# Output pairs of three attentions turned by plain transposes, their halves added by VectorE

## The chip, the cores and the metric

The kernel runs on one core of a Trainium2 chip. The metric is the device time of one execution in microseconds (us). Engines are TensorE (PE, and PEld for its weight loads), VectorE (DVE), ScalarE (ACT), GpSimd (POOL) and SyncE (SP, which here only issues transfers). Each runs its own instructions in order and waits for the others by semaphores.

## The reference

A transformer encoder of two layers, 1024 tokens of width 1024. In each layer a projection gives the inputs of four groups of heads (A to D), four heads each, with values of 64 columns. Three of them matter here:

```
A: o = softmax(q k^T * scale) v       grouped heads, two share k and v
B: o = softmax((qn kn^T + qr kr^T) * scale) v    low-rank keys and values
D: o = softmax(q k^T * scale + bias) v           over an 8 x 16 neighbourhood
```

C is a difference of two softmaxes. The outputs of all heads stand side by side (1024 x 1024), are normed, projected and added to x; an MLP follows. All is in fp32.

## The kernel before

Matmuls of the attentions take fp32r operands. So that the result is exact to about fp32, the probabilities are split in a high part (rounded by ScalarE) and a low part (what is left, by VectorE), and the values `v` are a tile of 128 columns: 64 of the high part and 64 of the low part of the same head.

One stage computes A and B (`attention_stage`, tag `ab`), one C (`difference_stage`), one D (`window_stage`), in this order, in each layer. A map is one head. A map has eight tiles of 128 queries (`NT` = 8), n counts the tiles of all maps, and two neighbouring tiles are a pair, g = n // 2. A and B have eight maps, 64 tiles and 32 pairs; D has four maps, 32 tiles and 16 pairs. In A and B each tile sees all 1024 keys, in D two or three tiles of keys.

The order on each engine is written out by hand, as a software pipeline over n:

- TensorE: `scores(n+2)` into PSUM (n+4 in D, where it comes after the transposes), `turn(n)` (the probabilities transposed, 8 transposes a tile in A and B, 2 or 3 in D), one half of `values` of the pair before (`ot` = v^T p^T, 128 x 256 for a pair, its 128 rows being the high and the low columns of v), and at each even n from 4 on `finish(n // 2 - 2)`.
- ScalarE: the exponential of a tile ahead with its sum (`exponential`, L1176; its last part is an accumulator read), the high part of the turned probabilities (L1158, L1584), and after odd tiles `lift`, which copies `ot` from PSUM to SBUF (L1166, L1590).
- VectorE: `maximum` of a tile ahead (L1204, L1617), the low part (`split` L1218 in A and B, `low` L1623 in D), and once a map, after an odd tile, `divide`.
- GpSimd: in A and B, sums and differences of blocks of the MLP's weights (L1730 to L1737), which use other columns of `mix` as working space; SyncE loads and stores these blocks.

`finish(g)` turns the pair back to tokens in rows and adds the halves in one step: a matmul for each of the two tiles with `ot` as the weights and the 128 x 64 matrix `fold` (two identities of 64 above each other) as the moving operand. It writes 64 columns for each tile into `o_ps`, which holds all eight tiles of a map:

```
last = nc.tensor.matmul(o_ps[:, i + j, :], ot[:, g % 2, j * P:(j + 1) * P],
                        fold[:, :], start=True, stop=True)
```

`divide(m)` takes the reciprocal of the eight sums of the map, waits until its four pairs are folded, multiplies `o_ps` with it and writes 64 columns of `mix`, the array of outputs. At the first pair of a later map `finish` waits until that division is done (`map_done`). C has a `finish` and a `divide` of the same form. Each stage ends at a barrier of all engines.

Of the kernel before, what the change touches and what calls it, by code (L numbers as in the profile page):

```python
# [23 lines left out]
ALU = mybir.AluOpType  # L24
ACT = mybir.ActivationFunctionType
AX_X = mybir.AxisListType.X
# [3 lines left out]
P = 128  # L30
SEQ, D, DEPTH = 1024, 1024, 2
NT = SEQ // P
KT = D // P
HALF = 512
HD = 64
# [100 lines left out]
def build(nc, a, out):  # L136
    with ExitStack() as ctx:
        S = Sems(ctx, nc)
# [9 lines left out]
        def ps(c, name, shape, dt=F32):  # L148
            return c.enter_context(nc.psum_tensor(f"{name}{next(names)}", shape, dt))
# [7 lines left out]
        ident = sb(ctx, "ident", [P, P])  # L157
# [862 lines left out]
        def attention_stage(tag, mem, prob_mem, maps, tiles, mix_cols, mix, fetch=None, values_landed=0, pool_work=None):  # L1020
# [15 lines left out]
            with ExitStack() as c, nc.Block() as block:  # L1036
# [6 lines left out]
                s_ps = ps(c, f"s_ps_{tag}", [P, 2, 2 * HALF])  # L1043
                t_ps = ps(c, f"t_ps_{tag}", [P, 2, HALF])
                ot_ps = ps(c, f"ot_ps_{tag}", [P, HALF])
                o_ps = ps(c, f"o_ps_{tag}", [P, NT, HD])

                if fetch is not None:
                    @block.sync
# [30 lines left out]
                @block.tensor  # L1080
                def _(pe):
                    def scores(n):
                        m, i = seq(n)
                        first, cnt = tiles[i][0:2]
                        if n >= 2:
                            pe.wait_ge(S["exp_done"], n - 1)
                        q_of, k_of = maps[m][0], maps[m][1]
                        for at in range(0, cnt * P, HALF):
                            w = min(HALF, cnt * P - at)
                            for j, (q, k) in enumerate(zip(q_of, k_of)):  # L1090
                                last = nc.tensor.matmul(s_ps[:, n % 2, at:at + w], q(i),  # L1091
                                                        k(first * P + at, first * P + at + w),
                                                        start=(j == 0), stop=(j == len(q_of) - 1))
                        last.then_inc(S["scores_done"], 1)

                    def turn(n):
                        m, i = seq(n)
                        pe.wait_ge(S["exp_done"], n + 1)
                        for p, k0, k1 in pieces(n):
                            if p >= 2:  # L1100
                                pe.wait_ge(S["pt_lo"], p - 1)
                            transposes(pe, t_ps[:, p % 2, :],
                                       lambda k: prob_of(n)[:, n % 2, (k0 + k) * P:(k0 + k + 1) * P], k1 - k0) \
                                .then_inc(S["ptr_done"], 1)

                    def values(g, half):
                        m, i = seq(2 * g)
                        if half == 0:
                            if g == 0 and values_landed:
                                pe.wait_ge(S["stack_landed"], values_landed)  # L1110
                            pe.wait_ge(S["pt_lo"], piece_end[2 * g + 2])
                            if g >= 1:
                                pe.wait_ge(S["ot_done"], g)
                        v, steps = maps[m][2], value_steps[i // 2]
                        cut = (len(steps) + 1) // 2
                        for at in range(0, cut) if half == 0 else range(cut, len(steps)):
                            k, cols = steps[at]
                            for j, pt in enumerate((pt_h, pt_l)):
                                last = nc.tensor.matmul(ot_ps[:, cols], v[:, k, :],
                                                        pt[:, g % 2, k - base_of[i // 2], cols],  # L1120
                                                        start=(at == 0 and j == 0),
                                                        stop=(at == len(steps) - 1 and j == 1))
                        if half == 1:
                            last.then_inc(S["pv_done"], 1)

                    def finish(g):
                        m, i = seq(2 * g)
                        pe.wait_ge(S["ot_done"], g + 1)
                        if m >= 1 and i == 0:
                            pe.wait_ge(S["map_done"], m)  # L1130
                        for j in range(2):
                            last = nc.tensor.matmul(o_ps[:, i + j, :], ot[:, g % 2, j * P:(j + 1) * P],
                                                    fold[:, :], start=True, stop=True)
                        last.then_inc(S["o_done"], 1)

                    scores(0)
                    scores(1)
                    for n in range(n_all + 3):
                        if n + 2 < n_all:
                            scores(n + 2)  # L1140
                        if n < n_all:
                            turn(n)
                        if 0 <= n // 2 - 1 < n_groups:
                            values(n // 2 - 1, n % 2)
                        if n >= 4 and n % 2 == 0:
                            finish(n // 2 - 2)
# [43 lines left out]
                def _(dve):  # L1190
# [20 lines left out]
                    def split(n):  # L1211
                        m, i = seq(n)
                        g, j = n // 2, n % 2
                        off = tiles[i][0] - base_of[i // 2]
                        for p, k0, k1 in pieces(n):
                            dve.wait_ge(S["pt_hi"], p + 1)
                            at = (slice(None), g % 2, slice(off + k0, off + k1), slice(j * P, (j + 1) * P))
                            nc.vector.tensor_tensor(pt_l[at], turned(p, k0, k1), pt_h[at], ALU.subtract) \  # L1218
                                .then_inc(S["pt_lo"], 1)

                    def divide(m):
                        zm = z[:, m * NT:(m + 1) * NT]
                        after(nc.vector.reciprocal(zm, zm))
                        dve.wait_ge(S["o_done"], (m + 1) * NT // 2)
                        zb = zm.unsqueeze(2).to_broadcast([P, NT, HD])
                        nc.vector.tensor_tensor(mix[:, :, mix_cols(m)], o_ps[:, :, :], zb, ALU.mult) \
                            .then_inc(S["map_done"], 1)

                    maximum(0)
                    maximum(1)  # L1230
                    for n in range(n_all + 4):
                        if n + 2 < n_all:
                            maximum(n + 2)
                        if n < n_all:
                            split(n)
                        if n >= NT + 3 and (n - 3) % NT == 0:
                            divide((n - 3) // NT - 1)
            end_stage()
# [222 lines left out]
        def window_stage(mem, maps, tiles, mix_cols, mix, fetch, values_landed):  # L1461
# [13 lines left out]
            with ExitStack() as c, nc.Block() as block:  # L1475
# [6 lines left out]
                s_ps = ps(c, "s_ps_d", [P, DEEP, HALF])  # L1482
                t_ps = ps(c, "t_ps_d", [P, 2, HALF])
                ot_ps = ps(c, "ot_ps_d", [P, HALF])
                o_ps = ps(c, "o_ps_d", [P, NT, HD])

                @block.gpsimd
                def _(pool):
# [18 lines left out]
                def _(pe):  # L1507
# [38 lines left out]
                    def finish(g):  # L1546
                        m, i = 2 * g // NT, 2 * g % NT
                        pe.wait_ge(S["ot_done"], g + 1)
                        if m >= 1 and i == 0:
                            pe.wait_ge(S["map_done"], m)  # L1550
                        for j in range(2):
                            last = nc.tensor.matmul(o_ps[:, i + j, :], ot[:, g % 2, j * P:(j + 1) * P],
                                                    fold[:, :], start=True, stop=True)
                        last.then_inc(S["o_done"], 1)

                    for n in range(DEEP):
# [47 lines left out]
                def _(dve):  # L1604
# [16 lines left out]
                    def low(n):  # L1621
                        dve.wait_ge(S["pt_hi"], n + 1)
                        nc.vector.tensor_tensor(pt_l[place(n)], turned(n), pt_h[place(n)], ALU.subtract) \  # L1623
                            .then_inc(S["pt_lo"], 1)

                    def divide(m):
                        zm = z[:, m * NT:(m + 1) * NT]
                        after(nc.vector.reciprocal(zm, zm))
                        dve.wait_ge(S["o_done"], (m + 1) * NT // 2)
                        nc.vector.tensor_tensor(mix[:, :, mix_cols(m)], o_ps[:, :, :],  # L1630
                                                zm.unsqueeze(2).to_broadcast([P, NT, HD]), ALU.mult) \
                            .then_inc(S["map_done"], 1)

                    for n in range(3):
                        maximum(n)
                    for n in range(n_all + 4):
                        if n + 3 < n_all:
                            maximum(n + 3)
                        if n < n_all:
                            low(n)  # L1640
                        if n >= NT + 3 and (n - 3) % NT == 0:
                            divide((n - 3) // NT - 1)
            end_stage()
# [1223 lines left out]
```

## Time and profile before

| | us |
|---|---|
| median of 3 runs | 2849.07 |
| lowest and highest | 2846.57, 2850.31 |
| span of the profiled execution | 2845.9 |
| busy: TensorE | 2682.9 (94%) |
| busy: VectorE | 1885.2 (66%) |
| busy: ScalarE | 1366.6 (48%) |
| busy: GpSimd | 556.2 (20%) |

A timeline row gives the start, the time of one or of a few like instructions, the engine, the line of the kernel, what is written from what, the shape and the count; in square brackets how long the engine was idle before it and who ended that. In the first layer A and B run from 272 to 486 us, C to 621 us and D from 623 to 676 us.

### The profile page before, as it was taken

To read this page: it belongs to the slowest core of one execution; us is meant where nothing else is said; L and a number is where in the kernel's file an instruction comes from. 1 tells how busy PE (TensorE), PEld (TensorE's weight loads), DVE (VectorE), ACT (ScalarE), POOL (GpSimd) and SP (SyncE) were. 2 spreads that over 40 slices of the span, in tenths; PEclk is the share of its full clock that TensorE was granted. 3 is DMA by queue.
4 is the path that set the end of the run, shared out by engine and by line. 5 is a ranking of instruction groups with operands and counts; after the bars stand their busy time and mean duration, and the time that the engine had idled before them with its cause. 6 is when DMAs were issued, how large, how long until landed. Compare 5 with 4: busy or idle time off the path is not lost. (4 is left out here: it accounts for less than half of the span.)

```text
span 2845.9 us, 36606 instructions
## 1 busy us (share of the span) xinstructions
PE 2682.9 (94%) x13768; PEld 2247.3 (79%) x13768; DVE 1885.2 (66%) x2760; ACT 1366.6 (48%) x2362; POOL 556.2 (20%) x487
## 2 busy tenths in 40 slices
PE   7999998988989999999989999989889899999998
PEld 5887997677868887888779879977778688878887
DVE  6514876977697876445874158769776987764456
ACT  4313776976543332433533147669754433334343
POOL 2211623970000000000022215349501000000000
PEclk9999999999999999999999999989989999999999
DMA  6543775462234445766623445854522344467665
GB/s 181 132 143 115 218 206 144 64 169 55 82 100 149 161 138 191 264 216 196 198 72 99 141 136 184 241 139 63 142 67 71 122 140 161 148 208 243 215 203 168
DMA packets 334122, 433.00 MB, mean 152 GB/s; under 512 B 86262, under 2 KB 211962, under 8 KB 333692
## 3 DMA queue, kind: packets, MB, share of 16 engines
q1 hardware_dynamic: 333084, 429.10, 49.8%
q8 instruction: 110, 1.80, 0.3%
q10 hardware_dynamic: 864, 1.57, 0.2%
q14 instruction: 64, 0.52, 0.1%
HBM read 288.00 MB, written 140.86 MB: 151 GB/s over the span
## 5 line engine op out<-in xcount | busy, mean ns | idle before, releaser
L2222 PE MATMUL f_ps<-dn_g 128*128 128x512 f32 x2688 | 615.5, 391 | 9.3 <-DVE dn_g L2585 9.3
L2222 PEld LDWEIGHTS f_ps<-dn_g 128*128 128x128 f32 x2688 | 506.0, 189 | 116.8 <-DVE dn_g L2585 6.2
L2585 DVE TENSOR_TENSOR dn_g<-dn_raw,dn_g 128x2048 fp32r<-128x2048 f32 x112 | 256.4, 2291 | 257.1 <-ACT dn_g L2313 256.9
L2313 ACT ACTIVATE dn_g<-dn_raw 128x2048 fp32r<-128x2048 f32 x112 | 214.6, 1916 | 349.8 <-PE f_ps L2222 273.4
L2156 PE MATMUL f_ps<-hc_h,up_w_h 128*128 128x512 f32 x640 | 250.4, 391 | 8.9 <-DVE up_w_l L2551 5.0
L2156 PE MATMUL f_ps<-hc_h,up_w_l 128*128 128x512 f32 x640 | 249.1, 389 | 0.0
L1204 DVE TENSOR_REDUCE nmax_ab<-s_ps_ab 128x1 f32<-128x1024 f32 x128 | 156.6, 1224 | 94.7 <-PE s_ps_ab L1091 94.7
L2156 PE MATMUL f_ps<-hc_ld,up_w_h 128*128 128x512 f32 x512 | 200.7, 392 | 0.0
L1158 ACT ACTIVATE pt_h_ab<-t_ps_ab 128x512 fp32r<-128x512 f32 x256 | 139.6, 597 | 86.9 <-PE t_ps_ab L197 86.7
L1218 DVE TENSOR_TENSOR pt_l_ab<-t_ps_ab,pt_h_ab 128x512 fp32r<-128x512 f32 x256 | 163.7, 680 | 4.9 <-ACT pt_h_ab L1158 4.9
L1413 DVE CUSTOM_DVE_ANT_0 s_ps_c<-s_ps_c,distance 128x1024 f32<-128x1024 f32 x128 | 156.9, 1227 | 13.8 <-PE s_ps_c L1285 13.8
L2156 PE MATMUL f_ps<-hc_lf,up_w_h 128*128 128x512 f32 x384 | 151.2, 394 | 13.6 <-DVE up_spare L2559 13.6
L1396 POOL TENSOR_TENSOR first_c<-first_c,second_c 128x1024 f32<-128x1024 f32 x64 | 152.8, 2387 | 5.3
L2156 PEld LDWEIGHTS f_ps<-hc_h,up_w_h 128*128 128x128 f32 x640 | 120.1, 188 | 37.1 <-DVE up_w_l L2551 7.1
L485 POOL TENSOR_TENSOR w_row_l<-w_row_first,w_row_h 128x512 fp32r<-128x512 f32 x12 | 15.8, 1347 | 668.3 <-ACT w_row_h L623 668.3
L1176 ACT ACTIVATE prob_ab<-s_ps_ab,nmax_ab 128x1024 f32<-128x1024 f32 x128 | 142.7, 1115 | 5.7 <-DVE nmax_ab L1204 5.2
L2156 PEld LDWEIGHTS f_ps<-hc_h,up_w_l 128*128 128x128 f32 x640 | 120.2, 188 | 25.1
L197 PE MATMUL t_ps_ab<-ident,prob_ab 128*128 128x128 f32 x1024 | 134.7, 274 | 1.4 <-DVE pt_l_ab L1218 1.4
L197 PEld LDWEIGHTS t_ps_ab<-ident,prob_ab 128*128 128x128 f32 x1024 | 119.9, 141 | 20.3 <-issue 3.4
L2284 ACT ACTIVATE up_w_h<-up_raw 128x512 fp32r<-128x512 f32 x96 | 60.0, 630 | 155.6 <-PE f_ps L2156 154.0
L1285 PE MATMUL s_ps_c<-c_k_s,c_q_s 128*128 128x512 f32 x256 | 100.2, 477 | 29.5 <-ACT first_c L1346 27.2
L2284 ACT ACTIVATE up_w_h<-up_s 128x512 fp32r<-128x512 f32 x128 | 80.0, 625 | 76.6 <-PE f_ps L2156 54.7
(321 smaller groups left out, 6327.5 us busy)
## 6 DMA issues: line engine op xcount, KB each, us to landing
act_blocks<-u_stage SPq DMA_DIRECT2D x32, 1792.0 KB, 6.6
dn_raw<-act_blocks SPq DMA_DIRECT2D x112, 512.0 KB, 3.9
mix<-in_w_down SPq DMA_DIRECT2D x128, 256.0 KB, 3.9
down_sums<-mix SPq DMA_DIRECT2D x128, 256.0 KB, 2.8
up_raw<-in_w_up SPq DMA_DIRECT2D x32, 1024.0 KB, 5.6
dn_raw<-down_sums SPq DMA_DIRECT2D x64, 512.0 KB, 5.0
dn_raw<-in_w_down SPq DMA_DIRECT2D x48, 512.0 KB, 4.9
w_raw<-in_w_in SPq DMA_DIRECT2D x16, 512.0 KB, 4.2
```

Source lines behind the costliest of these rows:

```text
L197: last = nc.tensor.transpose(dst[:, i * P:(i + 1) * P], src_of(i), ident[:, :])
L1158: nc.scalar.activation(pt_h[:, g % 2, off + k0:off + k1, j * P:(j + 1) * P], turned(p, k0, k1), ACT.Copy).then_inc(S["pt_hi"], 1)
L1176: nc.scalar.activation(prob_of(n)[:, n % 2, 0:cnt * P], s_ps[:, n % 2, 0:cnt * P], ACT.Exp, scale=1.0 if tiles[n % NT][2] is None else -1. ...
L1204: nc.vector.tensor_reduce(nmax[:, n:n + 1], s, AX_X, ALU.max, negate=True) \
L1218: nc.vector.tensor_tensor(pt_l[at], turned(p, k0, k1), pt_h[at], ALU.subtract) \
L1396: nc.gpsimd.tensor_tensor(first[:, n % 3, :], first[:, n % 3, :], second[:, n % 2, :], ALU.add).then_inc(S["combined"], 1)
L1413: nc.vector.tensor_tensor_reduce(out=s_ps[:, r, :], in0=s_ps[:, r, :], in1=bias(n % NT), scale=SLOPES[n // NT], scalar=MIN_START, op0=ALU. ...
L2156: last = nc.tensor.matmul(dst, wt[p % RING][:, k, :], tok, start=(opens[j] and k == 0 and i == 0), stop=(k == KT // 2 - 1 and i == 2), ski ...
L2222: last = nc.tensor.matmul(f_ps[:, bank0[pi] + i, :], lhs[:, down_slot[n % 4], 0, q, i * P:(i + 1) * P], rhs[:, down_slot[n % 4], 1, q, :], ...
L2284: nc.scalar.activation(w_h[x % RING][:, :, :], weight_block(x), ACT.Copy).then_inc(S["w_hi"], 1)
L2313: nc.scalar.activation(g_h[:, down_slot[n % 4]], dn_raw[:, n % 3], ACT.Copy).then_inc(S["d_hi"], 1)
L2585: nc.vector.tensor_tensor(g_l[:, down_slot[n % 4]], dn_raw[:, n % 3], g_h[:, down_slot[n % 4]], ALU.subtract) \
```

## The change

In A, B and D `finish` does a plain transpose of each tile of the pair (128 x 128, against the identity), into one of two halves of `o_ps`, whose shape becomes four tiles of 128 columns (the same bytes). VectorE then reduces the pair: a sum over an inner axis of two, whose elements stand 64 columns apart, written to the 64 columns of `mix` of both tiles (`add_halves`, once a pair, at even n). `divide` multiplies in place in `mix`. `finish(g)` waits for the reduction of the pair before instead of the division; `divide` waits for the reductions. C is unchanged.

```
             def finish(g):
                 m, i = seq(2 * g)
                 pe.wait_ge(S["ot_done"], g + 1)
-                if m >= 1 and i == 0:
-                    pe.wait_ge(S["map_done"], m)
+                if g >= 1:
+                    pe.wait_ge(S["pair_added"], g)
                 for j in range(2):
-                    last = nc.tensor.matmul(o_ps[:, i + j, :], ot[:, g % 2, j * P:(j + 1) * P],
-                                            fold[:, :], start=True, stop=True)
+                    last = nc.tensor.transpose(o_ps[:, 2 * (g % 2) + j, :], ot[:, g % 2, j * P:(j + 1) * P],
+                                               ident[:, :])
                 last.then_inc(S["o_done"], 1)
...
+            def add_halves(g):
+                m, i = 2 * g // NT, 2 * g % NT
+                dve.wait_ge(S["o_done"], g + 1)
+                pair = o_ps[:, 2 * (g % 2):2 * (g % 2) + 2, :]
+                nc.vector.tensor_reduce(mix[:, i:i + 2, mix_cols(m)], pair.rearrange("p j (a d) -> p j d a", a=2),
+                                        AX_X, ALU.add).then_inc(S["pair_added"], 1)
+
             def divide(m):
                 zm = z[:, m * NT:(m + 1) * NT]
                 after(nc.vector.reciprocal(zm, zm))
-                dve.wait_ge(S["o_done"], (m + 1) * NT // 2)
+                dve.wait_ge(S["pair_added"], (m + 1) * NT // 2)
                 zb = zm.unsqueeze(2).to_broadcast([P, NT, HD])
-                nc.vector.tensor_tensor(mix[:, :, mix_cols(m)], o_ps[:, :, :], zb, ALU.mult) \
-                    .then_inc(S["map_done"], 1)
+                nc.vector.tensor_tensor(mix[:, :, mix_cols(m)], mix[:, :, mix_cols(m)], zb, ALU.mult)
...
                 if n < n_all:
                     split(n)
+                if n >= 4 and n % 2 == 0:
+                    add_halves(n // 2 - 2)
                 if n >= NT + 3 and (n - 3) % NT == 0:
                     divide((n - 3) // NT - 1)
```

The same is done in D, where `low(n)` stands for `split(n)`.

## Rows read from the trace of the kernel before

**Rows 1.** Busy time by stretch (start:end, length, engines, clock, DMA): A, then D.

```profile
290.00:380.00 90.00, 90.00 (x663) 83.17 (x662) 73.90 (x96) 69.78 (x135) 40.09 (x56) 1.00 0.68 193
...
650.00:660.00 10.00, 9.64 (x75) 8.57 (x74) 8.09 (x25) 8.09 (x26) 0.00 (x0) 1.00 0.01 2
```

**Rows 2.** Weight loads of fold and transposes in A and B (ns min/median/max).

```profile
L1132 PEld LDWEIGHTS o_ps_ab<-fold,ot_ab x256: 186/192/193, 291.2 to 1897.2; 128*128 128x128 f32 x128
...
L197 PEld LDWEIGHTS t_ps_ab<-ident,prob_ab x1024: 138/141/231, 278.3 to 1891.9; 128*128 128x128 f32 x171
```

**Rows 3.** Timeline of one even tile of A.

```profile
320.94 0.54 PEld L1132 LDWEIGHTS o_ps_ab<-fold,ot_ab 128*128 128x128 f32 x4
...
321.39 0.19 PEld L1091 LDWEIGHTS s_ps_ab<-a_k_s,a_q_h 128*128 128x128 f32 x1
...
321.90 0.21 ACT L1176 ACTIVATION_READ_ACCUMULATOR prob_ab<-s_ps_ab,nmax_ab 128x1 f32 x1
...
322.21 1.03 PEld L197 LDWEIGHTS t_ps_ab<-ident,prob_ab 128*128 128x128 f32 x8
322.44 1.03 PE L197 MATMUL t_ps_ab<-ident,prob_ab 128*128 128x128 f32 x8
322.64 1.22 DVE L1204 TENSOR_REDUCE nmax_ab<-s_ps_ab 128x1 f32<-128x1024 f32 x1 [0.79 <-PE s_ps_ab L1091]
```

**Rows 4.** Timeline at A's start: a load that waits for an exponential.

```profile
276.57 0.19 ACT L1176 ACTIVATION_READ_ACCUMULATOR prob_ab<-s_ps_ab,nmax_ab 128x1 f32 x1
276.82 0.29 PEld L1091 LDWEIGHTS s_ps_ab<-a_k_s,a_q_h 128*128 128x128 f32 x1 [1.57 <-ACT prob_ab L1176]
```

**Rows 5.** Timeline of one even tile of B.

```profile
383.71 0.21 ACT L1176 ACTIVATION_READ_ACCUMULATOR prob_ab<-s_ps_ab,nmax_ab 128x1 f32 x1
...
384.47 1.03 PEld L197 LDWEIGHTS t_ps_ab<-ident,prob_ab 128*128 128x128 f32 x8
...
384.90 1.23 DVE L1204 TENSOR_REDUCE nmax_ab<-s_ps_ab 128x1 f32<-128x1024 f32 x1 [1.24 <-PE s_ps_ab L1091]
```

**Rows 6.** Timeline of D, weight loads: two transposes, then a fold.

```profile
638.43 0.26 PEld L197 LDWEIGHTS t_ps_d<-ident,prob_d 128*128 128x128 f32 x2
...
638.65 0.19 PEld L1515 LDWEIGHTS s_ps_d<-d_k_s,d_q_h 128*128 128x128 f32 x1
...
640.68 0.54 PEld L1552 LDWEIGHTS o_ps_d<-fold,ot_d 128*128 128x128 f32 x4
...
641.08 0.37 PEld L197 LDWEIGHTS t_ps_d<-ident,prob_d 128*128 128x128 f32 x3
```

**Rows 7.** Timeline of VectorE in D: a map's odd low parts, and the reciprocal.

```profile
647.94 0.56 DVE L1623 TENSOR_TENSOR pt_l_d<-t_ps_d,pt_h_d 128x384 fp32r<-128x384 f32 x1 [0.46 <-ACT pt_h_d L1584]
...
650.48 0.42 DVE L1623 TENSOR_TENSOR pt_l_d<-t_ps_d,pt_h_d 128x256 fp32r<-128x256 f32 x1
...
653.35 0.56 DVE L1623 TENSOR_TENSOR pt_l_d<-t_ps_d,pt_h_d 128x384 fp32r<-128x384 f32 x1 [0.32 <-ACT pt_h_d L1584]
...
655.98 0.56 DVE L1623 TENSOR_TENSOR pt_l_d<-t_ps_d,pt_h_d 128x384 fp32r<-128x384 f32 x1 [0.19 <-ACT pt_h_d L1584]
656.45 0.19 DVE L1628 RECIPROCAL z_d<-z_d 128x8 f32<-128x8 f32 x1
```

**Rows 8.** Timeline of the end of A and B.

```profile
484.47 0.52 PEld L1132 LDWEIGHTS o_ps_ab<-fold,ot_ab 128*128 128x128 f32 x4 [0.68 <-ACT ot_ab L1166]
...
485.24 0.69 DVE L1226 TENSOR_TENSOR mix<-o_ps_ab,z_ab 128x512 f32<-128x512 f32 x1 [3.81 <-PE o_ps_ab L1132]
```

**Rows 9.** Groups of VectorE: reductions (busy us, mean ns, idle before).

```profile
L2592 DVE TENSOR_REDUCE o_ss<-o_sq 128x16 f32<-128x1024 f32 x16 | 19.4, 1214 | 7.3 <-ACT o_sq L2318 7.1
...
L830 DVE TENSOR_REDUCE a_ss<-a_sq 128x6 f32<-128x384 f32 x16 | 8.8, 550 | 2.5 <-ACT a_sq L630 2.2
```

**Rows 10.** Timeline of the projection: GpSimd and VectorE reading SBUF together.

```profile
65.07 0.94 POOL L485 TENSOR_TENSOR w_b_l<-w_row_raw,w_b_h 128x352 fp32r<-128x352 f32 x1 [0.74 <-ACT w_b_h L623]
65.13 0.96 DVE L851 TENSOR_TENSOR a_t<-a_xn,sin_k 128x64 f32<-128x64 f32 x1
```

More of the change, by code:

```diff
@@ L1045, in attention_stage @@
                 ot_ps = ps(c, f"ot_ps_{tag}", [P, HALF])
-                o_ps = ps(c, f"o_ps_{tag}", [P, NT, HD])
+                o_ps = ps(c, f"o_ps_{tag}", [P, 4, 2 * HD])
                 if fetch is not None:
@@ L1484, in window_stage @@
                 ot_ps = ps(c, "ot_ps_d", [P, HALF])
-                o_ps = ps(c, "o_ps_d", [P, NT, HD])
+                o_ps = ps(c, "o_ps_d", [P, 4, 2 * HD])
                 @block.gpsimd
@@ L1548, in finish @@
                         pe.wait_ge(S["ot_done"], g + 1)
-                        if m >= 1 and i == 0:
-                            pe.wait_ge(S["map_done"], m)
+                        if g >= 1:
+                            pe.wait_ge(S["pair_added"], g)
                         for j in range(2):
-                            last = nc.tensor.matmul(o_ps[:, i + j, :], ot[:, g % 2, j * P:(j + 1) * P],
-                                                    fold[:, :], start=True, stop=True)
+                            last = nc.tensor.transpose(o_ps[:, 2 * (g % 2) + j, :], ot[:, g % 2, j * P:(j + 1) * P],
+                                                       ident[:, :])
                         last.then_inc(S["o_done"], 1)
@@ L1624, in low, with add_halves @@
                             .then_inc(S["pt_lo"], 1)
+                    def add_halves(g):
+                        m, i = 2 * g // NT, 2 * g % NT
+                        dve.wait_ge(S["o_done"], g + 1)
+                        pair = o_ps[:, 2 * (g % 2):2 * (g % 2) + 2, :]
+                        nc.vector.tensor_reduce(mix[:, i:i + 2, mix_cols(m)], pair.rearrange("p j (a d) -> p j d a", a=2),
+                                                AX_X, ALU.add).then_inc(S["pair_added"], 1)
                     def divide(m):
@@ L1628, in divide @@
                         after(nc.vector.reciprocal(zm, zm))
[L1629 to L1632, printed above, removed]
+                        dve.wait_ge(S["pair_added"], (m + 1) * NT // 2)
+                        zb = zm.unsqueeze(2).to_broadcast([P, NT, HD])
+                        nc.vector.tensor_tensor(mix[:, :, mix_cols(m)], mix[:, :, mix_cols(m)], zb, ALU.mult)
                     for n in range(3):
@@ L1640, in _ @@
                             low(n)
+                        if n >= 4 and n % 2 == 0:
+                            add_halves(n // 2 - 2)
                         if n >= NT + 3 and (n - 3) % NT == 0:
```

## The prediction

> **What bounds the kernel now.** I read first the busy time by stretch, then the order of instructions inside one pair of tiles in each of the two stages that the change touches, then the idle times of VectorE there.
>
> By stretch [rows 1], TensorE is busy all of the first 90 us of attention A and B (90.00 of 90.00) at full granted clock (1.00); VectorE is busy 73.90 there, GpSimd 40.09. In attention D TensorE is busy 9.64 of 10 us, VectorE 8.09. So in A and B a TensorE step removed is time gained, until another engine comes late; in D VectorE is close behind. The reader should see in both that the averages don't decide it: the gap ahead of each instruction does.
>
> The fold is in TensorE's row without a gap. 128 products leave 256 weight loads [rows 2], two each, while 1024 plain transposes leave 1024 loads, one each.
>
> **The change, part by part.**
>
> *The fold goes, two transposes come.* In A the first load of the fold starts at 320.94 and the next load after it, of the scores, at 321.39 [rows 3]: 0.45 us a pair. For transposes: eight loads take 1.03 us (same rows), so two take 0.26; in D two take 638.43 to 638.65, 0.22 [rows 6]. I take 0.24, so TensorE saves 0.21 a pair in A and B. In D the fold is 640.68 to 641.08, 0.40, and the pair of transposes stands next to others, 0.22: 0.18 saved.
>
> *What is late next in A.* The transposes of the next tile start loading at 322.21; their exponential's last part (the accumulator read) ends at 321.90 + 0.21 = 322.11 [rows 3]. From such an end to the TensorE load that waits for it takes 276.82 - (276.57 + 0.19) = 0.06 [rows 4]. With 0.21 less ahead of it TensorE would load at 322.00, but is let go at 322.17 only. It loads 0.23 ahead of the matmul (322.44 against 322.21), and a load takes 0.14 [rows 2]: matmul at 322.31 instead of 322.23. So 0.08 is given back and A gains 0.13 a pair. (Bounds: 0.04, if the whole 0.17 of the load's lateness counts; 0.21, if none.) The read's end doesn't move along with the fold: ScalarE is at work without a gap from the lift on, and the lift waits for values that stand ahead of the fold.
>
> *B.* There the read ends at 383.71 + 0.21 = 383.92 and the load waits for nothing until 384.47 [rows 5]: 0.55 of slack, so B keeps 0.21.
>
> *How many.* A stage has 32 pairs, 16 of A and 16 of B, but finish(g) runs two pairs late, so 13 of them stand among A's tiles, 15 among B's full tiles, and the rest in the run-out, counted below. 13 x 0.13 + 15 x 0.21 = 4.8 a layer; two layers: -9.7 us.
>
> *The reduction.* VectorE gets (32 + 16) x 2 = 96 reductions of 256 elements to 128 (32 pairs in A and B, 16 in D, two layers). No row shows that shape from PSUM. Reductions from SBUF take 0.550 us for 384 elements and 1.214 for 1024 [rows 9]: 1.04 ns an element, so 0.417 for 256; an operation of VectorE starts some 0.08 before the end of the one in front (656.45 against 655.98 + 0.56, [rows 7]), so the reduction holds the queue for 0.34. Bounds: 0.27 (256 elements at that slope and nothing fixed) and 0.69, the time of an operation of 512 elements [rows 8], if each element, read 64 columns from its partner, costs two steps. I take 0.42, since its nearest rows are of the same operation, and keep both ends.
>
> *Where it lies in A and B.* It is queued after split(n) of an even tile; behind it stands maximum(n+3), which waits for scores that TensorE issues after this same finish. Ahead of that maximum VectorE now waits 0.79 in A (322.64, [rows 3]) and 1.24 in B [rows 5]. The transposes are done before the split ends (loads from 320.94, split over at 321.85 = 322.64 - 0.79), so the new wait on o_done holds nothing up. TensorE's lead eats 0.21 of the gap; 0.58 and 1.03 are left for 0.34. Cost: none. Even 0.61 would cost A 0.03 at a maximum that isn't the late one. The wait of finish(g) on the addition of pair g-1 is for something done a tile and a half earlier.
>
> *Where it lies in D.* There the loop is: transposes of the odd tile, ScalarE's high part, VectorE's low part, the values, the fold, the next transposes. Four folds of a map shorten it by 4 x 0.18 = 0.72. But the reduction stands ahead of that low part. The low parts of the four odd tiles of a map start after idle times of 0.46, none, 0.32 and 0.19 [rows 7]; a reduction of 0.34 pushes them by 0, 0.34, 0.02 and 0.15, together 0.51. Net -0.21 a map, 8 maps: -1.7 us. Bounds: with 0.61 instead of 0.34 the pushes are 0.15, 0.61, 0.29 and 0.42, 1.47 less 0.72, +0.75 a map, +6.0; with nothing pushed, -5.8. The wait of the first fold of a map on the division of the map before also goes; VectorE's queue is what was late there, so I count nothing.
>
> *The division* keeps its 512 elements, now from SBUF, and I keep its 0.69. New is that both its inputs lie in SBUF while GpSimd reads SBUF. In the projection an operation of VectorE with 64 elements and two SBUF inputs takes 0.96 us, started 0.06 after a GpSimd operation of 0.94 [rows 10], where 64 elements would take 0.22 on the line through [rows 9]: 0.74 of waiting. GpSimd is busy 45% of A and B [rows 1]; 14 divisions there are not the last of a stage; at 0.40 on average for those that meet, 14 x 0.45 x 0.40 = 2.5 us of VectorE, of which I let the A part, about a third, reach the path: +0.7 (bounds 0 and 14 x 0.74 = 10.4). The Trainium skill, "SBUF — State Buffer", section "Who interferes with whom", has it that a VectorE instruction with two SBUF inputs contends with a GpSimd instruction that reads SBUF; by it every division that meets one waits, which those rows bear out for the one shown.
>
> *The end of each stage.* The last fold of A and B starts loading at 484.47 and the division at 485.24 [rows 8], 0.77 later; the reciprocal was done long before. Afterwards: 0.77 - 0.21 = 0.56 to the last reduction, 0.34 for it, then the reciprocal, now queued behind it, with 0.19 [rows 7] and 0.06 for the signal [rows 4]: 1.15. That is +0.38 at each of four ends (A and B, and D, in two layers): +1.5 us.
>
> Sum: -9.7 - 1.7 + 0.7 + 1.5 = -9.2 us. The span of the profiled execution is 2845.9, and of what lies around it nothing is listed; the span lies 3.2 under the median of 2849.07 and 0.7 under the lowest, so it is an execution like the others, and the sum is taken off the median: 2839.9 us, 0.32% less.
>
> **The rivals.**
>
> *A strided reduction that costs 0.69.* For: the inner axis of two lies 64 columns apart in PSUM, and no row reads PSUM so. Against: the reductions that the rows show pay by the element. A and B stay as they are; D turns to +6.0, the four ends each take 0.27 more (+1.1): -9.7 + 6.0 + 0.7 + 1.5 + 1.1 = -0.4, 2848.7 us, no change. The Trainium skill, "SBUF — State Buffer", section "Door 1: The DMA port swizzle", says that PSUM has lines of 8 bytes and that access which is not contiguous slows matmuls much; carried over to VectorE it would make this rival the likelier, and no run here shows it.
>
> *VectorE becomes the bound of D, and the kernel slower.* Same place, but the reduction takes as long as 1024 elements, 1.22 us, holding the queue 1.14: pushes 0.68, 1.14, 0.82, 0.95, 3.59 less 0.72 = 2.87 a map, +23; ends +3.2: -9.7 + 23 + 0.7 + 1.5 + 3.2 = +18.7, 2868 us. It decides from a reduction of some 0.7 us on; nothing in the rows speaks for more than two steps an element.
>
> *ScalarE holds A, and D gives nothing.* For: TensorE's slack in A is 0.10 at the read's end, and D has an odd tile with no idle time. A at 0.04 a pair, D at 0: 2 x (13 x 0.04 + 15 x 0.21) = 7.3 less, +0.7 +1.5: -5.1, 2844.0 us. Against: the load runs ahead of the matmul.
>
> *The transposes cost what the fold did.* Then only the additions remain: +2 to +6, some 2853 us, no change. 1024 loads for 1024 transposes speak against it.
>
> **How the numbers follow.** Forecast 0.71 (own range 2835 to 2843); reduction of 0.69, 0.09; ScalarE and D, 0.10; VectorE bound, 0.07; costly transposes, 0.03. A measurement of this kernel can tell 0.2%, 5.7 us, from no change: faster is under 2843.4, slower over 2854.8. The forecast is faster, and half of the ScalarE case; the rest of that case, the strided one and the costly transposes are the same: faster 0.76, same 0.17, slower 0.07. The range goes from 2833, where A and D lose nothing and no division is held (2 x 28 x 0.21 = 11.8, D -5.8, ends +1.5), to 2849.5, which takes in the strided reduction.
>
> **What would show it.** Right: 192 instructions of the transposes at the fold's place, one load each; a pair of B 0.21 shorter and one of A about 0.13; reductions near 0.42 us with the idle time ahead of odd maxima shrunk, none ahead of the reduction for TensorE; D's maps within 0.5 of before; some divisions in A and B over 0.69. Wrong: reductions of 0.69 or more, D's low parts starting without idle time and its maps longer; or TensorE in A waiting over 0.1 for the exponential.

## The result, and the profile after

The changed kernel takes 2830.97 us (median of four runs, 2830.31 to 2833.17) against 2848.61 (2846.57 to 2850.31) before: a ratio of 0.9934, with a 95% interval of 0.9919 to 0.9948. The forecast was 2839.9, with a range from 2833.0. The direction was right, but the gain is 17.6 us and not 9.2, and the time lies below the range.

Groups of the kernel after, by line (durations in ns as min/median/max, first and last start, forms):

```profile
L1132 PEld LDWEIGHTS o_ps_ab<-ident,ot_ab x128: 137/139/144, 292.9 to 1887.0; 128*128 128x128 f32 x128
...
L1638 DVE TENSOR_REDUCE mix<-o_ps_d x32: 410/414/425, 631.2 to 2075.1; 128x128 f32<-128x256 f32 x32
...
L1225 DVE TENSOR_REDUCE mix<-o_ps_ab x64: 406/413/426, 293.7 to 1887.4; 128x128 f32<-128x256 f32 x64
```

In A and B, 128 transposes leave 128 weight loads, one each, where the fold's 128 products left 256 [rows 2]. The reduction takes 0.41 us in both stages; the estimate was 0.42.

The place in A that answers to [rows 3], timeline of the kernel after (start, duration, engine, line):

```profile
320.34 0.20 ACT L1176 ACTIVATION_READ_ACCUMULATOR prob_ab<-s_ps_ab,nmax_ab 128x1 f32 x1
...
321.51 0.24 PEld L1132 LDWEIGHTS o_ps_ab<-ident,ot_ab 128*128 128x128 f32 x2
...
321.72 0.19 PEld L1091 LDWEIGHTS s_ps_ab<-a_k_s,a_q_h 128*128 128x128 f32 x1
...
322.32 0.41 DVE L1225 TENSOR_REDUCE mix<-o_ps_ab 128x128 f32<-128x256 f32 x1
322.45 0.21 ACT L1176 ACTIVATION_READ_ACCUMULATOR prob_ab<-s_ps_ab,nmax_ab 128x1 f32 x1
322.53 0.39 PE L1091 MATMUL s_ps_ab<-a_k_s,a_q_l 128*128 128x512 f32 x1
322.53 1.02 PEld L197 LDWEIGHTS t_ps_ab<-ident,prob_ab 128*128 128x128 f32 x8
...
322.96 1.22 DVE L1204 TENSOR_REDUCE nmax_ab<-s_ps_ab 128x1 f32<-128x1024 f32 x1 [0.22 <-PE s_ps_ab L1091]
```

Two transposes hold TensorE's loads for 321.72 - 321.51 = 0.21 us, where the fold held them 0.45. The next tile's transposes load at 322.53, while the exponential's read that was forecast to let them go ends only at 322.66. So they don't wait for that one. VectorE's addition stands in the old idle time ahead of the odd maximum, of which 0.22 is left from 0.79.

The clearest measure is the distance between the reciprocals of two maps, which come once a map. Timeline of VectorE after, A, B and D:

```profile
336.75 0.19 DVE L1230 RECIPROCAL z_ab<-z_ab 128x8 f32<-128x8 f32 x1
359.65 0.19 DVE L1230 RECIPROCAL z_ab<-z_ab 128x8 f32<-128x8 f32 x1
...
412.00 0.19 DVE L1230 RECIPROCAL z_ab<-z_ab 128x8 f32<-128x8 f32 x1
438.64 0.19 DVE L1230 RECIPROCAL z_ab<-z_ab 128x8 f32<-128x8 f32 x1
...
640.38 0.19 DVE L1643 RECIPROCAL z_d<-z_d 128x8 f32<-128x8 f32 x1
...
650.72 0.19 DVE L1643 RECIPROCAL z_d<-z_d 128x8 f32<-128x8 f32 x1
```

A map of A takes 22.90, one of B 26.64, one of D 10.34 (10.34 to 10.38 over both layers, 10.37 in the sums below). In the kernel before, the same distances are 23.81, 27.44 and 11.10. A map has four pairs, so a pair of A is 0.23 shorter, a pair of B 0.20 and a map of D 0.73. In D these distances repeat in each kernel below to within 0.04 us from map to map and from layer to layer, so a single profile settles a tenth of a microsecond there, which the whole time can't. Of A and B the same two distances of the first layer are taken in all kernels.

By stage (first scores of a stage to the first scores of the next; D to the first square of the output projection):

| stage, layer | before | after |
|---|---|---|
| A and B, layers 1 and 2 | 214.1, 212.5 | 208.2, 206.4 |
| C | 137.3, 137.8 | 137.2, 137.0 |
| D | 53.0, 53.1 | 50.8, 50.7 |

The starts are read to a tenth of a microsecond, so an entry can be off by 0.1. A, B and D together give 5.9 + 6.1 + 2.2 + 2.4 = 16.6 of the 17.6 us; C, which nothing changed, differs by 0.1 and 0.8. What lies outside attention took between 2036.9 and 2045.2 us in the profiles of all the kernels here, with nothing changed in it. Comparisons of whole times are therefore only good to a few microseconds, and the verdicts below rest on the stages and the maps.

### The profile page after: what moved, and what is told of

Read it like the earlier page. It is cut to its first block and busy times, and to the rows that moved or that the text cites. A ratio compares the mean times of both kernels' runs of the same rounds, so it can differ in the third digit from the quotient of the medians.

```text
span 2831.4 us, 36390 instructions
## 1 busy us (share of the span) xinstructions
PE 2660.4 (94%) x13576; PEld 2223.1 (79%) x13576; DVE 1913.7 (68%) x2856; ACT 1365.8 (48%) x2362; POOL 556.7 (20%) x487
```

## The experiments

The theory at first: the gain is TensorE's time at the fold, whole in A as in B; and in D the four folds' time comes off until VectorE's queue paces it (8.83 of its work a map plus four additions of 0.34 make 10.19). Part of that fell. All distances are in one table, in us a map:

| kernel | A | B | D |
|---|---|---|---|
| before | 23.81 | 27.44 | 11.10 |
| after | 22.90 | 26.64 | 10.37 |
| fold_kept | 23.82 | 27.44 | 10.73 |
| turned_twice | 23.79 | 27.42 | 10.85 |
| lift_twice | 22.91 | 26.64 | 10.95 |
| added_twice | 22.91 | 26.64 | 11.38 |
| after_odd | | | 10.60 |
| folds_unread | | | 10.73 |
| no_adds | | | 10.19 |
| folds_waiting | | | 11.10 |
| after_waiting | | | 10.50 |
| pool_divides | | | 10.24 |

**ab_only and d_only**: the diff's part for A and B alone, and the part for D alone.

> The change made in attention A and B alone, D left as before. Theory 1 (TensorE's queue paces A and B alike, so each pair of tiles gets the whole 0.20 us by which two transposes are shorter than the fold): A and B (first scores to the first scores of C) 208.2 and 206.4 us in the two layers, 5.9 and 6.1 less than before; D at before's 53.0; the whole 12 us under before, ratio 0.9958. Rival A (the exponential's end lets A keep 0.13 a pair or less, as predicted): about 8 us less, ratio 0.9971, with TensorE idle ahead of A's transposes. Rival B (part of the 17.6 us comes from stages that the change doesn't touch): this run and the one of D alone together come out well short of 17.6.

> The change made in D alone, A and B left as before. Theory 1 (the whole of the four folds' time comes off the loop of a map): D (first scores to the first square) 50.8 instead of 53.0, a map 10.36 instead of 11.10; both layers together 4.5 to 6 us less, ratio 0.9980 to 0.9984. Rival (as predicted, the additions push the odd low parts): a map 0.21 shorter, ratio 0.9994, no difference that can be measured.

Measured: ab_only has a ratio of 0.9971 (0.9961 to 0.9982), A and B at 208.1 and 206.5, D at 53.0 and 53.2. d_only has 0.9983 (0.9975 to 0.9992), A and B at 212.5 in both layers, D at 50.8 and 50.6. By stage theory 1 is met twice, and the two parts don't touch each other. By the whole time ab_only falls short (8 us and not 12) and would speak for rival A. But its profile has 2045.2 us outside attention, against 2038.1 in the profile of before, in stages that no part of the change touches, and by its stages 12 us are there. Rival B, for which the whole times of the two runs speak as well (0.29 and 0.17 per cent, some 13 us together), fails by the stages, which carry nearly all of the difference.

**fold_kept**: the changed kernel's slots, waits and division, with the fold.

```diff
-    last = nc.tensor.transpose(o_ps[:, 2 * (g % 2) + j, :], ot[:, g % 2, j * P:(j + 1) * P],
-                               ident[:, :])
+    last = nc.tensor.matmul(o_ps[:, 2 * (g % 2) + j, :], ot[:, g % 2, j * P:(j + 1) * P],
+                            fold[:, :], start=True, stop=True)
...
-    nc.vector.tensor_reduce(mix[:, i:i + 2, mix_cols(m)], pair.rearrange("p j (a d) -> p j d a", a=2),
-                            AX_X, ALU.add).then_inc(S["pair_added"], 1)
+    nc.vector.tensor_copy(mix[:, i:i + 2, mix_cols(m)], pair).then_inc(S["pair_added"], 1)
```

> As the changed kernel, with slots for pairs, an operation of VectorE a pair (a copy of 128 elements, nothing to add) and the division from SBUF, but with the fold's product in place of the two transposes. Theory 1 (the gain is the fold's time on TensorE): pairs of A and B at before's 5.96 and 6.86, A and B at 213 to 214 us, a map of D back at 11.0 to 11.1, the whole within 3 us of before, ratio 0.999 to 1.001. Rival (the gain comes from the reordering: no wait of the first fold of a map on the division, the division from SBUF): D at 10.4 a map and the whole 5 to 17 us under before.

Measured: ratio 1.0001 (0.9992 to 1.0010). A and B are back at the distances of before, so all of their gain is the fold's time on TensorE. D is not back: 10.73, neither 11.10 nor 10.4. Both theories miss there, and half of D's gain comes with the reordering.

**turned_twice, lift_twice, added_twice**: one engine's work for a pair done twice, on TensorE, ScalarE and VectorE in turn.

```diff
-    for j in range(2):
+    for j in (0, 1, 0, 1):
         last = nc.tensor.transpose(
```
```diff
+    nc.scalar.activation(spare[:, :], ot_ps[:, 0:2 * P], ACT.Copy)
     nc.scalar.activation(ot[:, g % 2, :], ot_ps[:, 0:2 * P], ACT.Copy) \
```
```diff
+    nc.vector.tensor_reduce(spare[:, :, :], pair.rearrange("p j (a d) -> p j d a", a=2),
+                            AX_X, ALU.add)
     nc.vector.tensor_reduce(mix[:, i:i + 2, mix_cols(m)], pair.rearrange("p j (a d) -> p j d a", a=2),
```

> The changed kernel with both transposes of a pair done twice: four instead of two. Theory 1 (TensorE paces): 0.21 to 0.26 us more a pair of A and of B, 7 to 8 us more a layer there; in D up to 0.88 a map, or 0.7 if VectorE's queue there leaves 0.17 of slack on TensorE; the whole 20 to 23 us over the changed kernel, 3 to 5 over before, ratio 1.001 to 1.002. Rival (ScalarE's exponential holds A in the changed kernel): A takes the first 0.1 to 0.2 of it for nothing, 4 to 5 us less than that.

> The changed kernel with the lift of a pair done twice on ScalarE, the first time into a spare tile; 0.38 us more a pair ahead of the next exponential. Theory 1 (the exponential that A's transposes need was issued a tile earlier and is over about 2 us before them, so ScalarE has slack in A): A unchanged, 89.3 to 91.1 us, B unchanged at 117.1. In D ScalarE is busy 0.86 of the time and works in the same loop: 0 to 0.3 a pair, D up to 55.5. Rival (ScalarE's exponential holds A, as predicted): A 0.3 a pair longer, 94 us or more.

> The changed kernel with the addition of a pair's halves done twice on VectorE, the first time into a spare tile; 96 operations of 0.41 us more, each holding VectorE's queue 0.34. Theory 1 (VectorE has 0.22 us and more to spare ahead of an odd maximum in A and B, and none in D): A and B within 1.5 us of the changed kernel's 208.2 and 206.4; in D the whole 4 x 0.34 = 1.36 a map, less the 0.17 by which a map of 10.36 stands over VectorE's floor of 10.19: 4.8 to 5.4 a layer, D at 55.5 to 56.2. Rival (as predicted, an addition in D is paid only where an odd low part starts without idle time, and waits elsewhere take it up): D at 52.5 or less. Together 10 to 13 us over the changed kernel by theory 1, 3 to 5 by the rival.

Measured: ratios 1.0009 (1.0000 to 1.0018), 0.9965 (0.9951 to 0.9979) and 0.9964 (0.9951 to 0.9977). In A and B only TensorE's second set is paid, 0.22 a pair in A and 0.20 in B; ScalarE's and VectorE's are hidden to 0.01 us a map. So ScalarE does not hold A, and VectorE has room for two additions a pair. In D all three are paid in part: 0.48 of TensorE's four times 0.22, 0.58 of ScalarE's four lifts of 0.38, 1.01 of VectorE's 1.36. So in D theory 1, with 0.7 to 0.88 for the transposes and 1.36 - 0.17 for the additions, misses both. No one engine paces D; what is put on any of them costs a part of its time.

**after_odd**: in D the addition issued after the odd low part.

```diff
-    if n >= 4 and n % 2 == 0:
+    if n >= 5 and n % 2 == 1:
         add_halves(n // 2 - 2)
```

> The changed kernel with the addition of a pair's halves in D issued after the odd low part, not ahead of it; the same instructions. Theory 1 (VectorE's queue is full in D, so only its sum counts): D within 0.3 us of the changed kernel's 50.7. Rival (the loop through the odd low part paces D, and an addition ahead of it pushes it): 0.1 to 0.3 a pair less, D at 46 to 49.

Measured: ratio 0.9938 (0.9923 to 0.9953), D at 51.2 and 51.3, a map 0.23 longer. Both miss: the rival's gain isn't there, and theory 1's 0.3 for the stage is passed by 0.2 to 0.3. An addition ahead of the odd low part is the cheaper place. In the traces (24 us of D each) TensorE's loads wait 3.5 us for low parts in both kernels, while ScalarE's exponentials wait 2.7 us for the maxima instead of 1.2; why they do isn't shown.

**no_adds and folds_unread**: D without the additions, with transposes and with the fold.

```diff
+    nc.gpsimd.memset(mix[:, :, mix_cols(m)], 1.0).then_inc(S["mix_set"], 1)
...
-    if g >= 1:
-        pe.wait_ge(S["pair_added"], g)
...
-    if n >= 4 and n % 2 == 0:
-        add_halves(n // 2 - 2)
```

> The changed kernel, in D without the additions of the halves (the division reads a tile set to one by GpSimd before; the outputs of D's attention are left out) and so without TensorE's wait for them. What is open is why a map of D takes 10.37 and not the predicted 10.89. Theory H1 (the additions cost D nothing, the folds' 0.72 is all that shows): 10.3 to 10.4. Theory H2 (the additions cost about what a second set of them did, 1.0 a map, and more than the folds' 0.72 came off): 9.3 to 9.8.

> As no_adds, with the fold's products in place of the transposes: against the kernel before, a map's first fold no longer waits for the division, and the division reads SBUF. Under H1 11.0 to 11.1, the folds being the whole difference. Under H2 either the wait was worth more than predicted (10.1 to 10.6 a map, then 0.7 less with transposes), or the four folds cost far over 0.72 (11.0 here, 9.3 to 9.8 with transposes).

Measured: 10.19 and 10.73. Neither H1 nor H2 holds as stated. The additions cost 10.37 - 10.19 = 0.18 a map. Transposes against folds are worth 10.73 - 10.19 = 0.54. And 11.10 - 10.73 = 0.37 comes off before either. VectorE's floor of 10.19 was a coincidence: without the 1.36 of additions the map takes just that, so the floor isn't what paced it. The sum was also too high, as one map of D shows, from reciprocal to reciprocal, in folds_unread, no_adds and the changed kernel (start:end, length, busy of PE, PEld, DVE, ACT and POOL, granted clock, DMA):

```profile
638.33:649.05 10.72, 10.55 (x82) 9.61 (x82) 8.83 (x28) 9.01 (x29) 0.00 (x0) 1.00 0.01 3
```
```profile
637.13:647.33 10.20, 9.95 (x74) 8.90 (x74) 8.83 (x28) 9.04 (x29) 0.00 (x0) 1.00 0.01 3
```
```profile
640.38:650.72 10.34, 9.97 (x74) 8.88 (x74) 9.59 (x31) 9.13 (x29) 0.00 (x0) 1.00 0.01 3
```

With the additions VectorE is busy 9.59 us of the map and not 10.19. The three prices hold in this order only. With an operation of VectorE for each pair in both, the transposes are worth 10.73 - 10.37 = 0.36 (fold_kept against the changed kernel).

**folds_waiting and after_waiting**: the old wait for the division put back, on folds_unread and on the changed kernel.

```diff
     pe.wait_ge(S["ot_done"], g + 1)
+    if m >= 1 and i == 0:
+        pe.wait_ge(S["map_done"], m)
...
-    nc.vector.tensor_tensor(mix[:, :, mix_cols(m)], mix[:, :, mix_cols(m)], zb, ALU.mult)
+    nc.vector.tensor_tensor(mix[:, :, mix_cols(m)], mix[:, :, mix_cols(m)], zb, ALU.mult) \
+        .then_inc(S["map_done"], 1)
```

> As folds_unread, with the wait put back: in D the first fold of a map waits for the division of the map before. If that wait is what the 0.37 a map was (in the kernel before TensorE's load of that fold stands idle 0.36 until the division is over): 11.05 to 11.15 a map. Rival (the slots for pairs or the division from SBUF gave it): 10.73 as without the wait.

> The changed kernel with the same wait put back in D: the first transposes of a map wait for the division of the map before. If the wait is the price: 0.2 to 0.45 a map more than 10.37. Rival (the additions stand ahead of the division anyway, and the wait on the addition before covers it): 10.37.

Measured: 11.10 and 10.50. The first is the kernel before to the hundredth, with slots and a division from SBUF: with folds, the 0.37 is the wait, nothing else. It is there to be read in the trace of the kernel before (D, timeline; in brackets the idle time ahead and what ended it):

```profile
656.68 0.69 DVE L1630 TENSOR_TENSOR mix<-o_ps_d,z_d 128x512 f32<-128x512 f32 x1
...
657.48 0.52 PEld L1552 LDWEIGHTS o_ps_d<-fold,ot_d 128*128 128x128 f32 x4 [0.36 <-issue]
657.51 0.63 PE L1552 MATMUL o_ps_d<-fold,ot_d 128*128 128x64 f32 x4 [0.19 <-DVE mix L1630]
```

The division ends at 656.68 + 0.69 = 657.37, and TensorE's loads stand idle 0.36 until then, once a map. The idle time ahead of the load is put down to "issue"; the row of the matmul under it names the division. In the changed kernel the same wait costs 10.50 - 10.37 = 0.13, less than the 0.2 to 0.45 expected.

**near_columns**: the two columns of an addition side by side, not 64 apart.

```diff
-    pair.rearrange("p j (a d) -> p j d a", a=2),
+    pair.rearrange("p j (d a) -> p j d a", a=2),
```

> The changed kernel with the two columns that a reduction adds side by side in PSUM, not 64 apart (sums of the wrong columns; the halves themselves are left out). Theory 1 (a column's distance costs nothing): 0.41 to 0.42 us for a reduction, a map of D 10.37. Rival (each far column costs a step more): the reduction well under 0.41, 0.3 or less, and a map of D 0.3 or more shorter.

Measured, its groups of reductions (ns as min/median/max):

```profile
L1225 DVE TENSOR_REDUCE mix<-o_ps_ab x64: 407/412/425, 292.4 to 1884.8; 128x128 f32<-128x256 f32 x64
...
L1638 DVE TENSOR_REDUCE mix<-o_ps_d x32: 411/414/426, 629.9 to 2072.9; 128x128 f32<-128x256 f32 x32
```

The same 0.41 as at 64 columns: between these two distances VectorE shows no difference.

**c_too**: the same change made in C as well (pair slots, transposes, additions at the end of an iteration, division from SBUF).

```diff
-    last = nc.tensor.matmul(o_ps[:, (2 * g + j) % NT, :], ot[:, j * P:(j + 1) * P],
-                            fold[:, :], start=True, stop=True)
+    last = nc.tensor.transpose(o_ps[:, 2 * (g % 2) + j, :], ot[:, j * P:(j + 1) * P], ident[:, :])
...
+    if s >= 2 and s % 2 == 0:
+        add_halves(s // 2 - 1)
```

> The changed kernel with the same change made in attention C too, where VectorE is busy 0.96 of the time and TensorE 0.90. Theory 1 (the change pays where TensorE paces and costs where VectorE does): 16 additions of 0.34 a layer more on VectorE's queue, C at 140 to 143 us instead of 137.1, the whole 6 to 11 us over the changed kernel. Rival (a shorter fold is time gained wherever it stands): C at 134, 6 us less in all.

Measured: ratio 0.9994 (0.9985 to 1.0004); C takes 144.6 and 146.0 us instead of 137.2 and 137.0, more than theory 1's 140 to 143. Almost the whole gain of A, B and D is lost again. The theory left out two things, the division and a wait behind it. In the groups of VectorE in C (us 490 to 600: count, busy us, mean ns), with the change in C:

```profile
L1439 DVE TENSOR_REDUCE mix<-o_ps_c 128x128 f32<-128x256 f32 x12 | 5.0, 415 | 0.0
...
L1447 DVE TENSOR_TENSOR mix<-mix,z_c 128x512 f32<-128x512 f32 x3 | 4.3, 1418 | 0.1
```

and in the changed kernel, where C still divides from PSUM:

```profile
L1439 DVE TENSOR_TENSOR mix<-o_ps_c,z_c 128x512 f32<-128x512 f32 x3 | 2.1, 692 | 0.1
```

From SBUF, beside a GpSimd that is busy 98.20 of these 110 us, the division takes 1.42 us instead of 0.69; that holds for three of the four in each layer, and the last takes 0.69. One map of C from reciprocal to reciprocal, with the change in C and then in the changed kernel (columns as in the rows of D above):

```profile
533.44:566.59 33.15, 28.34 (x170) 22.08 (x170) 32.01 (x63) 28.67 (x62) 28.63 (x17) 0.95 0.14 32
```
```profile
536.62:566.64 30.02, 27.73 (x178) 21.57 (x177) 29.97 (x59) 28.42 (x61) 28.59 (x17) 1.00 0.13 30
```

The map is 3.13 us longer. Four additions and the held division, 4 x 0.34 + 0.73 = 2.09, are what VectorE's work grows by (32.01 against 29.97). The rest is VectorE standing idle, behind the held division (the same columns, then VectorE's row from the timeline):

```profile
535.00:536.00 1.00, 0.34 (x3) 0.14 (x2) 1.00 (x2) 0.00 (x0) 0.00 (x0) 1.00 0.00 0
536.00:537.00 1.00, 0.00 (x0) 0.00 (x0) 1.00 (x4) 0.66 (x1) 0.57 (x1) 1.00 0.00 0
...
540.00:541.00 1.00, 1.00 (x5) 0.70 (x5) 0.00 (x0) 0.84 (x2) 1.00 (x2) 0.50 0.00 0
```
```profile
541.02 1.23 DVE L1421 CUSTOM_DVE_ANT_0 s_ps_c<-s_ps_c,distance 128x1024 f32<-128x1024 f32 x1 [1.05 <-PE s_ps_c L1293]
```

TensorE does 0.34 us of work from 535 to 537, its granted clock then falls to the lower level (0.50, 1.2 GHz), and VectorE waits 1.05 for scores that are computed there. In the changed kernel the clock is 1.00 all through the map. That the lower clock makes the wait is read from the trace; no run tests it alone.

**pool_divides**: reciprocals ahead of a map's last addition, and GpSimd divides D's maps but the last.

```diff
+    pool.wait_ge(S["z_inverted"], m + 1)
+    pool.wait_ge(S["pair_added"], (m + 1) * NT // 2)
+    nc.gpsimd.tensor_tensor(mix[:, :, mix_cols(m)], mix[:, :, mix_cols(m)], zb, ALU.mult) \
+        .then_inc(S["pool_divided"], 1)
...
+    if (n - 2) % NT == 0:
+        invert((n - 2) // NT - 1)
     add_halves(n // 2 - 2)
```

> The changed kernel with the reciprocals issued ahead of the last addition of a map, and with GpSimd, idle in D, dividing D's maps but the last. If VectorE's queue paces D: 0.6 to 0.7 us less on it for each of three maps, 0.4 to 0.6 of that on the path (a second set of additions cost 0.74 of its queue time), D 49.0 to 49.6, and 0.2 us off each stage end: 4 to 5 us under the changed kernel, ratio to before 0.992. Rival (the division isn't on the path of D's loop): no change but the stage ends, D 50.5.

Measured: ratio 0.9935 (0.9921 to 0.9948), the changed kernel's own. D's map gets 0.13 shorter for a division of 0.69 taken off VectorE, D is 50.5 and 50.3, and A and B (206.4 in both layers) end no earlier that could be told. The expectation of 0.4 to 0.6 a map fails; D's floor lies elsewhere. No version here beats the changed kernel's whole time by more than the intervals.

## Why the prediction was wrong in size

**What bounds (right for A and B).** TensorE paces both: a product taken off it comes off the map, one put back returns, and work on the other two is free (fold_kept, turned_twice, lift_twice, added_twice).

**"What is late next in A" (wrong).** The step took the accumulator read at 321.90 [rows 3] for the exponential that the transposes at 322.21 need. It is that of the tile after. ScalarE issues an exponential ahead of the previous tile's high parts, so the one needed was read at 320.34 in the timeline after, and was over at 320.54, 2.0 us before the load at 322.53. [Rows 3] held the contradiction: the scores that load at 321.39 wait by the code for the same exponential as the transposes behind them, and started half a microsecond before that read. A pair of A gains 0.23 and not 0.13, above even the 0.21 of the bound, as two transposes hold the loads 0.21 and not the 0.24 taken. That is 13 x 0.10 x 2 = 2.6 us of the 7.4 that the sum missed by stages (16.6 less 9.2); D makes 3.7 and the division 0.7, both below.

**B (right).** 0.20 a pair against 0.21.

**D: "I count nothing" for the wait on the division (wrong).** It was 0.37 a map. The argument was that VectorE's queue was late there; but the same late division held TensorE's next fold, and that row wasn't read. It comes once at each of three later maps in a layer, six times in all: 2.2 us, which even the low end of the range left out.

**D: the folds' 0.72 (too high).** They are worth 0.54 a map. The loads' work falls by as much as was forecast (9.61 to 8.90 in the rows of one map above), but their idle time grows from 10.72 - 9.61 = 1.11 to 10.20 - 8.90 = 1.30: part returns as waiting for low parts. Waits of TensorE's loads in D, us 635 to 659 (us in total, times, longest), with folds and then with transposes, neither with additions:

```profile
PEld ot_ps_d L1549 <- DVE pt_l_d L1631: 2.0, 7, 0.4
```
```profile
PEld ot_ps_d L1549 <- DVE pt_l_d L1631: 2.7, 7, 0.7
```

**D: the pushes' 0.51 (the step that failed most by method).** The idle times ahead of the four odd low parts [rows 7] were compared with 0.34 one by one and the remainders added up. The additions cost 0.18 a map. In the kernel after, all four odd low parts start without idle time, but two of the four even ones still wait for ScalarE (timeline of VectorE after, an odd and an even one in turn, half a map):

```profile
645.13 0.42 DVE L1631 TENSOR_TENSOR pt_l_d<-t_ps_d,pt_h_d 128x256 fp32r<-128x256 f32 x1
...
646.53 0.42 DVE L1631 TENSOR_TENSOR pt_l_d<-t_ps_d,pt_h_d 128x256 fp32r<-128x256 f32 x1 [0.45 <-ACT pt_h_d L1592]
...
647.68 0.55 DVE L1631 TENSOR_TENSOR pt_l_d<-t_ps_d,pt_h_d 128x384 fp32r<-128x384 f32 x1
...
648.98 0.56 DVE L1631 TENSOR_TENSOR pt_l_d<-t_ps_d,pt_h_d 128x384 fp32r<-128x384 f32 x1 [0.22 <-ACT pt_h_d L1592]
```

So, as I read it, a push at one low part is taken up in the idle time ahead of the next, and doesn't add up over the map. Once that idle time is used, pushes do add up: the second set of additions cost 1.01. In all, D was forecast at -0.72 + 0.51 + 0 = -0.21 a map and came, in the order in which the runs took the parts away, to -0.54 + 0.18 - 0.37 = -0.73: 2.3 us less a layer by stage, against a forecast of 0.5 (its end included), 3.7 us over both layers.

**The reduction (right).** 0.41 us, and the rival of the strided reduction fell with near_columns. The Trainium skill's rule, "SBUF — State Buffer", section "Door 1: The DMA port swizzle", on PSUM access that is not contiguous, carries no price over to VectorE here: 0.412 us at one column's distance and 0.413 at 64.

**The division (mechanism right, its price to the time not).** Divisions of A and B in the timeline after, the held one with the GpSimd operation beside it:

```profile
438.86 1.22 DVE L1233 TENSOR_TENSOR mix<-mix,z_ab 128x512 f32<-128x512 f32 x1
...
465.51 0.69 DVE L1233 TENSOR_TENSOR mix<-mix,z_ab 128x512 f32<-128x512 f32 x1
```
```profile
438.79 0.74 POOL L1753 TENSOR_TENSOR mix<-mix 128x256 f32<-128x256 f32 x1
```

Two of the first layer's eight are held (this one, and one of 0.96), and the map after a held one takes the same 26.64, so the +0.7 of the sum was nothing: VectorE had the room. In C, where it has none, c_too shows the price. This agrees with the Trainium skill, "SBUF — State Buffer", section "Who interferes with whom": a VectorE instruction with two SBUF inputs contends with a GpSimd one that reads SBUF.

**The end of a stage (nearly right).** From the last load of transposes to the division, in A and B after:

```profile
479.77 0.20 PEld L1132 LDWEIGHTS o_ps_ab<-ident,ot_ab 128*128 128x128 f32 x2 [0.68 <-ACT ot_ab L1166]
...
480.25 0.42 DVE L1225 TENSOR_REDUCE mix<-o_ps_ab 128x128 f32<-128x256 f32 x1 [1.44 <-PE o_ps_ab L1132]
480.59 0.19 DVE L1230 RECIPROCAL z_ab<-z_ab 128x8 f32<-128x8 f32 x1
480.82 0.69 DVE L1233 TENSOR_TENSOR mix<-mix,z_ab 128x512 f32<-128x512 f32 x1
```

480.82 - 479.77 = 1.05, against 0.77 [rows 8]: +0.28, where +0.38 was forecast. What stays open is which chain paces D at 10.19 a map without additions; the runs show only that it is not VectorE's queue alone. TensorE is the nearest to full there (9.95 of 10.20), but the ends of its matmuls are modelled, and of a second set of transposes it paid only 0.48 of 0.88.

## What to carry to other kernels

Before a wait is priced, find in the code which instance of a tile is waited for, and look for an instruction ahead of the waiting one that needs the same event: if that one has started, the event is past. Where a loop goes through three engines, don't add up pushes over the single steps; and where a stage's last operation is also waited for by its next round, read the row of the waiter before writing zero. Work moved from a pacing engine to an idle one is a gain only where it is idle: the same edit gave 6 us a layer in A and B and cost 8 in C, where the late engine also left TensorE idle and its clock fell.

## What the runs showed of the hardware

A division whose inputs both lie in SBUF takes 0.69 us alone and, where it was held in C, 1.42 on average beside a GpSimd that is busy 98.20 of 110 us on tiles in SBUF; with one input in PSUM it takes 0.69 beside the same work of GpSimd.

The first microseconds of A aren't alike in all runs. Windows over the start of A in layer 1 (start:end, length, busy of PE, PEld, DVE, ACT and POOL, granted clock, DMA), of the kernel after and then of d_only:

```profile
268.00:272.00 4.00, 0.95 (x8) 0.74 (x7) 3.76 (x4) 2.00 (x2) 0.00 (x0) 1.00 0.97 194
...
276.00:278.00 2.00, 1.36 (x4) 0.54 (x2) 1.52 (x2) 1.05 (x2) 0.00 (x0) 0.50 0.86 244
278.00:280.00 2.00, 1.79 (x4) 1.40 (x5) 0.62 (x1) 1.36 (x4) 0.98 (x2) 0.50 0.42 148
280.00:282.00 2.00, 2.00 (x10) 1.92 (x9) 1.42 (x2) 0.60 (x1) 1.92 (x4) 0.50 0.00 0
```
```profile
278.00:280.00 2.00, 2.00 (x14) 1.73 (x15) 1.02 (x2) 1.68 (x3) 1.56 (x3) 1.00 0.12 40
```

TensorE is nearly idle between the projection and A (0.95 of 4 us), and the clock falls to its lower level (0.50, 1.2 GHz). In the one profile it stays there until after 282, in the other it is back at full speed by 278. A took 91.1 us there in the kernel after, where its second layer took 89.3; before, 93.7 and 92.2. Such a difference of 1.5 to 1.8 us between the layers is not the change's.
